# Layer 0's memory keys, tile 1's rows and the first feed-forward pass in another order

**Profiler page.** The page is one execution under the profiler, slowest core; times in us unless marked ns, Lnnn a source line. Parts: engine busy times, 40 slices in busy tenths (PEclk is TensorE's granted clock), DMA queues, the critical chain, the costliest instruction groups (busy, mean ns, idle before and its releaser), DMA issues.

```text
span 2110.4 us, 43919 instructions; the slowest of 8 cores (2084.7 to 2110.4 us)
## 1 busy us (share of the span) xinstructions
PE 1849.6 (88%) x15368; PEld 992.9 (47%) x15368; DVE 988.5 (47%) x2078; ACT 857.9 (41%) x1601; POOL 485.5 (23%) x532
## 2 busy tenths in 40 slices
PE   4567888899889999998978788888799999998998
PEld 2233434455445455454544445545444454544655
DVE  3444554644344455356644343423444543555544
ACT  2255442411324324423546667677543234222211
POOL 1121123011013223224431112223133232220110
PEclk8698998899989999998988898989999999999999
DMA  9733335897848767659772224465577877665992
GB/s 205 135 62 74 51 41 85 116 120 91 121 61 118 112 105 110 94 81 177 159 132 41 40 43 62 62 92 83 81 106 110 117 104 107 95 84 81 195 148 74
DMA packets 188172, 209.83 MB, mean 99 GB/s; under 512 B 13132, under 2 KB 125900, under 8 KB 187963
## 3 DMA queue, kind: packets, MB, share of 16 engines
q0 software_dynamic: 173152, 175.29, 59.5%
q1 hardware_dynamic: 14811, 31.74, 4.3%
HBM read 360.69 MB, written 20.51 MB: 181 GB/s over the span
## 4 chain that ended last, share of the span: by engine, by line
PE 73%; DVE 9%; ACT 7%; issue 6%; DMA 3%; ACTq 0%; DVEq 0%; POOL 0%; another core or an unknown queue 0%; SPq 0%; POOLq 0%
PE bank L779 30%; PE bank L795 14%; PE bank L694 3%; PE bank L1091 2%; PE bank L535 2%; DVE xn L1611 2%; PE bank L938 2%; PE bank L664 2%; PE bank L1024 2%; PE bank L757 2%; PE bank L1042 2%; DVE hT L1690 2%; ACT rstd L1191 2%; PE bank L1065 2%; PE bank L496 1%
## 5 line engine op out<-in xcount | busy, mean ns | idle before, releaser
L779 PE MATMUL bank<-xn,wgu 128*128 128x512 bf16 (+1 forms) x3520 | 670.6, 350 | 7.4 <-DVE xn L1611 4.1
L779 PEld LDWEIGHTS bank<-xn,wgu 128*128 128x128 bf16 x3520 | 312.6, 98 | 332.5 <-issue 21.4
L1690 DVE TENSOR_TENSOR hT<-bank,hT 128x512 f32<-128x512 f32 (+1 forms) x560 | 322.3, 606 | 131.4 <-PE bank L1091 64.4
L1822 DVE TENSOR_TENSOR aT<-bank,sg 128x512 bf16<-128x512 f32 (+1 forms) x220 | 133.8, 611 | 472.4 <-PE bank L779 261.8
L795 PE MATMUL bank<-aT,wdn 128*128 128x512 bf16 (+1 forms) x1760 | 339.2, 351 | 14.1 <-DVE hT L1690 12.0
L2310 POOL DMA_INDIRECT Vr<-cv,idx x128 | 124.8, 975 | 580.9 <-PE bank L694 281.9
L795 PEld LDWEIGHTS bank<-aT,wdn 128*128 128x128 bf16 x1760 | 156.3, 98 | 178.0 <-issue 25.3
L1311 ACT ACTIVATE sg<-bank 128x512 f32<-128x512 f32 (+1 forms) x220 | 116.3, 533 | 272.1 <-PE bank L779 267.4
L1547 ACT ACTIVATE PT<-bank,biasJ 128x512 bf16<-128x512 f32 (+3 forms) x320 | 179.1, 623 | 83.0 <-PE bank L1042 40.8
L2245 POOL DMA_DIRECT2D wgu<-w_gu x88 | 78.7, 901 | 362.6 <-PE bank L779 339.2
L1284 ACT ACT_TABLE_LOAD x55 | 70.6, 1283 | 172.2 <-DVE tmpS L1765 146.3
(11 more groups left out here) (281 smaller groups left out, 2193.8 us busy)
## 6 DMA issues: line engine op xcount, KB each, us to landing
wgu<-w_gu POOLq DMA_DIRECT2D x88, 512.0 KB, 11.5
wdn<-w_down POOLq DMA_DIRECT2D x20, 1024.0 KB
stg<-xp SPq DMA_DIRECT2D x16, 512.0 KB
y_p<-stg SPq DMA_DIRECT2D x16, 512.0 KB
wmkv<-w_mkv POOLq DMA_DIRECT2D x4, 1024.0 KB, 41.3
mks<-cmk POOLq DMA_DIRECT2D x16, 256.0 KB, 4.9
mvs<-cmv POOLq DMA_DIRECT2D x16, 256.0 KB, 4.4
Kr<-cmk POOLq DMA_DIRECT2D x16, 256.0 KB
```

Source lines behind the costliest of these rows:

```text
L779: mm = e.matmul(bk[:, 0:n], lhsT=WGU[l][s][:, kk, half, jj * 128:(jj + 1) * 128], rhs=xn[i][:, kk, :], start=kk == 0, stop=kk == 7)
L1690: e.tensor_tensor(out=hT[i][:, c, :], in0=B.t(key)[:, 0:n], in1=hT[i][:, c, :], op=ALU.add).then_inc(*B.drain(key))
L1822: e.tensor_tensor(out=aT[AT[p][i]][:, 2 * jb + jj, :], in0=B.t(key)[:, 0:n], in1=sg[SGS[(l, j, i)]][:, 0:n], op=ALU.mult).then_inc(*B.drai ...
```

**Old kernel.**

| stretch of core 0, us | TensorE busy, us | VectorE | ScalarE | granted clock | DMA share |
|---|---|---|---|---|---|
| 60 to 80 | 7.78 | 9.91 | 7.17 | 0.80 | 1.11 |
| 80 to 100 | 11.48 | 9.04 | 6.32 | 0.50 | 0.40 |
| 140 to 160 | 12.23 | 10.99 | 5.70 | 0.76 | 0.35 |
| 160 to 180 | 12.90 | 10.73 | 7.95 | 0.76 | 0.34 |
| 200 to 220 | 19.05 | 12.60 | 7.00 | 1.00 | 0.25 |
| 340 to 360 | 18.66 | 7.78 | 1.39 | 0.96 | 0.29 |
| 360 to 380 | 16.58 | 8.67 | 13.35 | 0.83 | 1.07 |
| 380 to 400 | 14.09 | 12.78 | 16.03 | 0.90 | 1.24 |
| 430 to 460 | 30.00 | 14.42 | 3.50 | 1.00 | 0.95 |

**Reference program.**

```python
def memory_kv(mem, g_mem, w_mem_kv, g_mem_k):          # mem: 256 rows x 1024
    k, v = jnp.split(rmsnorm(mem, g_mem) @ w_mem_kv, 2, axis=-1)
    k = rmsnorm(k.reshape(B, M, MEM_HEADS, MEM_HEAD_DIM), g_mem_k)      # 4 heads x 128
    return k, v.reshape(B, M, MEM_HEADS, MEM_HEAD_DIM)

# per layer l, in decoder()
z = rmsnorm(h, g_mix[l]) @ w_in[l]
z_tok, z_mem = z[..., :512], z[..., 512:]
tok, st = pool_mix(pool_prev[l], z_tok, w_pool[l], pool_scale[l])       # layer 0
qm = rmsnorm(z_mem.reshape(B, S, MEM_HEADS, MEM_HEAD_DIM), g_mem_q[l])
mo = mem_attention(qm, mem_k[l], mem_v[l]).reshape(B, S, MEM_WIDTH)
h = h + jnp.concatenate([tok, mo], axis=-1) @ w_out[l]
h = h + swiglu(rmsnorm(h, g_ffn[l]), w_gu[l], w_down[l])
if l == 0:
    k_new, v_new, logf_new = shared_kv(h, g_kv, w_kv, g_fox_k, w_fg, b_fg)
```

**Modification.** The memory keys of a unit come in four stages (project, scales, cast, keys); those of layer 1 lie a chunk of tile 0 apart, from chunk 2 on. Those of layer 0 have the sample rows' transposes, the next unit's projection and the sample's input projection between them. VectorE copies the rows of tile 1 ahead of the sample's pooled means, which move from before tile 0 into its first two chunks, and the copy of the sample's pooling state goes with them. Within a chunk, memory values, denominators and outputs come ahead of the head norm, and loads ahead of the pooled rows. The bank of the sample's memory values changes from 5 to 4. Tile 3's output projection is cut in two, with the sample's and the first two norms between. The first feed-forward pass takes the sample with tile 2, the second tiles 0, 1 and 3, so tile 0's input for the key projection moves from step 30/31 of the second pass to steps 49/50 of 51.

```diff
@@ -132,8 +132,8 @@
 GROUPS = [(0, 4), (4, 4), (8, 4), (12, 4), (16, 4), (20, 2)]
-PASSES = ((0, (4, 0)), (0, (1, 2, 3)), (1, (0, 1, 2)), (1, (3, 4)))
-AT = ({4: 0, 0: 1}, {1: 1, 2: 2, 3: 3}, {0: 1, 1: 2, 2: 3}, {3: 1, 4: 0})
+PASSES = ((0, (4, 2)), (0, (0, 1, 3)), (1, (0, 1, 2)), (1, (3, 4)))
+AT = ({4: 0, 2: 1}, {0: 1, 1: 2, 3: 3}, {0: 1, 1: 2, 2: 3}, {3: 1, 4: 0})
 NBLK = 11
@@ -368,7 +368,7 @@
     KTg = [sb("KTg%d" % i, [128, 4, 2, 128], BF16, a) for i in range(2)]
-    wS = [sb("wS0", [128, 8, 512], BF16, [place["xn0"]]), sb("wS1", [128, 8, 512], BF16, [place["Vr1"]]),
+    wS = [sb("wS0", [128, 8, 512], BF16, [place["xn2"]]), sb("wS1", [128, 8, 512], BF16, [place["Vr1"]]),
           sb("wS2", [128, 8, 512], BF16, [place["xn3"]])]
@@ -401,7 +401,9 @@
     OUT0 = {2: (0,), 3: (1,), 4: (2,), 5: (3,), 6: (4, 5), 7: (6, 7)}
-    MEM1 = {4: ("project", 2), 5: ("keys", 2), 6: ("project", 3), 7: ("keys", 3)}
+    MEM1 = {2: (("project", 2),), 3: (("scales", 2),), 4: (("cast", 2), ("project", 3)), 5: (("keys", 2), ("scales", 3)),
+            6: (("cast", 3),), 7: (("keys", 3),)}
+    NEXT0 = (0, 1, 3)
     BLOCKS = [[(c, kc) for c in range(4) for kc in range(4 * J + 4)] for J in range(4)]
@@ -596,7 +598,7 @@
                 kn = ("mns", n)
-                bk = B.take(SHORT, kn)
+                bk = B.take(MOVED, kn)
                 w.wait_ge(*B.empty(kn))
@@ -838,11 +840,7 @@
         norm(("mix", 0, 4))
-        memory_keys(0, 0)
         memory_project(0, 1)
-        memory_keys(0, 1)
-
-        w.wait_ge(T.sem("w0in"), 32)
         for hb in range(2):
@@ -853,6 +851,9 @@
             tr.then_inc(*B.full(key))
+        memory_keys(0, 0)
+
+        w.wait_ge(T.sem("w0in"), 32)
 
@@ -864,31 +865,33 @@
         in_proj(0, 4, w0in)
+        memory_keys(0, 1)
         norm(("mix", 0, 0))
...
                 chunk0(i, c)
+                if 3 <= g < 7:
+                    mem_values(0, i, g - 3)
                 if 1 <= g <= 4:
...
                     sample_memory_values(s0 - 2)
+                if i < 3 and g < 2:
+                    load(LOADS[7 + 4 * i + 2 * g:9 + 4 * i + 2 * g], EXTRA)
                 if i and g < 2:
...
                     pooled(i - 1, 2 * g + 1, EXTRA)
-                if i < 3 and g < 2:
-                    load(LOADS[7 + 4 * i + 2 * g:9 + 4 * i + 2 * g], EXTRA)
-                if g == 2 and i == 0:
+                if g == 3 and i == 0:
                     for g4 in range(4):
                         pooled(4, g4, EXTRA)
-                if 3 <= g < 7:
-                    mem_values(0, i, g - 3)
                 if i and g in OUT0:
...
                     norm(("mix", 0, i + 1))
-                if i == 0 and g in MEM1:
-                    (memory_project if MEM1[g][0] == "project" else memory_keys)(*UNITS[MEM1[g][1]])
+                for what, k in MEM1.get(g, ()) if i == 0 else ():
+                    if what in ("project", "keys"):
+                        (memory_project if what == "project" else memory_keys)(*UNITS[k])
                 if 2 <= g < 6:
@@ -914,10 +917,11 @@
         sample_memory_values(15)
-        out_proj(0, 3)
+        out_proj(0, 3, range(4))
         out_proj(0, 4)
+        norm(("ffn", 0, 2))
         norm(("ffn", 0, 4))
-        norm(("ffn", 0, 0))
+        out_proj(0, 3, range(4, 8))
 
@@ -971,7 +975,7 @@
             if u in (2, 4, 6):
-                norm(("ffn", 0, u // 2))
+                norm(("ffn", 0, NEXT0[u // 2 - 1]))
 
@@ -983,7 +987,7 @@
                 sample_queries((u - 5) // 2)
-            elif u == 31:
+            elif u == 50:
                 column_sums(0, ALL)
@@ -1288,7 +1292,7 @@
             if l == 0:
-                return B.filled(("ip", 0, 3, CHUNKS[7])) if i in (2, 3) else B.filled(("op", 0, 4, 7))
+                return B.filled(("ip", 0, 3, CHUNKS[7])) if i in (2, 3) else B.filled(("op", 0, 4 if i == 4 else 3, 7))
             if i == 3:
@@ -1333,18 +1337,24 @@
 
-        def memory_keys(k):
+        def memory_scales(k):
             l, mc = UNITS[k]
-            kt = ("mkt", l, mc)
             u = ("m", l, mc)
...
             e.activation(out=small[:, 8:12], in_=small[:, 4:8], func=AF.Exp, scale=-0.5).then_inc(*T.inc("krs", u))
+
+        def memory_cast(k):
+            u = ("m",) + UNITS[k]
             w.wait_ge(*T.at("kn", u))
...
                 w.wait_ge(*B.filled(("mkt",) + UNITS[k - 1]))
-            e.copy(out=kb16[:, :], in_=mout[("k", l, mc)][:, :]).then_inc(*T.inc("kb16", u))
+            e.copy(out=kb16[:, :], in_=mout[("k",) + UNITS[k]][:, :]).then_inc(*T.inc("kb16", u))
+
+        def memory_keys(k):
+            l, mc = UNITS[k]
+            kt = ("mkt", l, mc)
             w.wait_ge(*B.filled(kt))
@@ -1353,9 +1363,12 @@
         norm(("mix", 0, 4))
+        memory_scales(0)
+        memory_cast(0)
+        memory_project(1)
+        memory_scales(1)
         memory_keys(0)
-        memory_project(1)
-        memory_keys(1)
+        memory_cast(1)
 
@@ -1379,6 +1392,7 @@
             head_norm(0, 4, c)
+        memory_keys(1)
         norm(("mix", 0, 0))
@@ -1388,24 +1402,24 @@
                     pool_input(i, c)
+                if 3 <= g < 7:
+                    den(0, i, g - 3)
                 if 1 <= g <= 4:
                     head_rstd(0, i, CHUNKS[g - 1])
+                if i < 3 and g < 2:
+                    load(LOADS[7 + 4 * i + 2 * g:9 + 4 * i + 2 * g])
                 if i and g < 2:
...
                     pooled(i - 1, 2 * g + 1)
-                if i < 3 and g < 2:
-                    load(LOADS[7 + 4 * i + 2 * g:9 + 4 * i + 2 * g])
-                if g == 2 and i == 0:
+                if g == 3 and i == 0:
                     for g4 in range(4):
                         pooled(4, g4)
-                if 3 <= g < 7:
-                    den(0, i, g - 3)
                 if 2 <= g <= 4 and i < 3:
...
                     norm_rstd(("mix", 0, i + 1))
-                if i == 0 and g in MEM1:
-                    (memory_project if MEM1[g][0] == "project" else memory_keys)(MEM1[g][1])
+                for what, k in MEM1.get(g, ()) if i == 0 else ():
+                    {"project": memory_project, "scales": memory_scales, "cast": memory_cast, "keys": memory_keys}[what](k)
                 if g % 2:
@@ -1418,8 +1432,8 @@
         e.copy(out=stg_t(("psp",))[0:15, 0:512], in_=B.t(("zs", 2))[0:15, :]).then_inc(*B.drain(("zs", 2)))
+        norm(("ffn", 0, 2), xn_free(0, 2))
         norm(("ffn", 0, 4), xn_free(0, 4))
-        norm(("ffn", 0, 0), xn_free(0, 0))
 
@@ -1482,9 +1496,9 @@
             if u in (1, 3, 5):
-                squares(("ffn", 0, u // 2 + 1), xn_free(0, u // 2 + 1))
+                squares(("ffn", 0, NEXT0[u // 2]), xn_free(0, NEXT0[u // 2]))
             elif u in (2, 4, 6):
-                norm_rstd(("ffn", 0, u // 2))
+                norm_rstd(("ffn", 0, NEXT0[u // 2 - 1]))
 
@@ -1502,9 +1516,9 @@
                     head_norm(1, 4, c)
-            elif u == 30:
-                squares(("kv", 0), B.filled(("ip", 1, 4, 3)))
-            elif u == 31:
+            elif u == 49:
+                squares(("kv", 0), B.filled(("gu", 0, 21, 0, 1)))
+            elif u == 50:
                 column_rstd(0)
@@ -1956,10 +1970,6 @@
         norm(("mix", 0, 0))
-        for g in range(4):
-            pool_mean(4, g)
-        for g in range(4):
-            e.tensor_copy(out=zst[:, g, :].rearrange("p (b j) -> p b j", b=BPC), in_=zes[:, g, :, 9:24]).then_inc(*T.inc("zst", g))
 
@@ -1974,35 +1984,43 @@
                     pool_input(i, c)
+                if 3 <= g < 7:
+                    mem_output(0, i, g - 3)
                 if 1 <= g <= 4:
...
                     sample_memory_output(s0 - 2)
+                if i < 3 and g < 2:
+                    load(LOADS[7 + 4 * i + 2 * g:9 + 4 * i + 2 * g])
                 if g == 0 and i:
...
                     tail(i - 1)
-                if i < 3 and g < 2:
-                    load(LOADS[7 + 4 * i + 2 * g:9 + 4 * i + 2 * g])
-                if 3 <= g < 7:
-                    mem_output(0, i, g - 3)
+                if i == 0 and g < 2:
+                    pool_mean(4, 2 * g)
+                    pool_mean(4, 2 * g + 1)
+                if i == 0 and g == 1:
+                    for g4 in range(4):
+                        e.tensor_copy(out=zst[:, g4, :].rearrange("p (b j) -> p b j", b=BPC), in_=zes[:, g4, :, 9:24]).then_inc(*T.inc("zst", g4))
                 if g >= 5:
...
                     norm(("mix", 0, i + 1), ((0, 1), (2, 3, 4), (5, 6, 7))[g - 5])
-                if i == 0 and g in MEM1:
-                    (memory_project if MEM1[g][0] == "project" else memory_keys)(MEM1[g][1])
+                for what, k in MEM1.get(g, ()) if i == 0 else ():
+                    if what in ("project", "scales"):
+                        (memory_project if what == "project" else memory_keys)(k)
                 if g % 2:
                     sample_memory_keys(s0)
+        sample_memory_output(14)
```

(10 more changed lines are left out.)

**Estimate beforehand.** The prediction took in-order TensorE, waiting mostly for cast memory keys in layer 0's mixer, to set the time. Its terms 9 + 20 + 5 + 4 - 5 gave 33 us of gain, so 2075 us, between 2060 and 2093 us.

**After the run.** Faster: a run takes 1.7% less time than it did.

The changed kernel takes 2073.99 us (median of 4 runs, lowest 2070.14) where the kernel before takes 2108.89 us (median of 4, 2104.76 to 2111.39). The ratio is 0.983 with a 95% interval of 0.9802 to 0.9858. The medians lie 34.9 us apart. Some runs, here the one of 2123.38 us, took longer with the four cores of one die at a lower granted clock; they are in the medians and not in the ratios.

The account below looks back on a forecast made before the run.

Parts of the forecast that it names:

- The start: Before tile 0's first chunk: work put between layer 0's key stages wins back 9 of 13.6 us of TensorE waits.
- Tile 0's mixer: Layer 0's mixer, tile 0: without waits for layer 1's keys and tile 1's rows, 20 of 22.8 us return.
- Tiles 1 to 3: Layer 0's mixer: the bank of the sample's values and earlier mem-output may save 2 us per tile, together 5.
- The feed-forward: Layer 0's feed-forward: half an output projection covers norms, gaining 4 us; tile 0's late scaled key input costs 5 us.
- The rival: Tile 0: VectorE and ScalarE chains set its pace, 14 us return, later parts cost 22 us: 2116 us; slower 0.02.

**Why the prediction was right, and the step of it that was wrong.**

The forecast was 2075 us from 33 us of gain; measured were 2073.99 us and 34.9 us. The main cause is that TensorE no longer waits for the cast memory keys. Before, four such waits took 30.1 us between 40 and 420 us; after, one of 1.0 us is left. With the four stages of layer 1's keys put back together, and nothing else, two waits of 18.1 us in all returned, tile 0's mixer grew from 57.6 to 74.9 us, the end of the mixer (the start of tile 3's output projection) fell back 16.7 us and the kernel took 2089.46 us. That is about half of the 31.5 us that the change gains up to there, and by the ratios to the kernel before, 0.9885 against 0.983, 12 of the 36 us of the whole. With the start alone put back, layer 0's two waits returned, 13.6 us, and the end of the mixer fell back 7.4 us. Together that is some three quarters of the gain, if the two add. A part of each is not the wait itself but the lower clock that TensorE was granted: with layer 1's keys together tile 0's waits grew by 13.4 us in all and its length by 17.3 us. TensorE takes its instructions in order, so a transpose that waits for ScalarE's cast holds back the chunk behind it, which needed nothing from the cast. The Trainium skill, page "PSUM — Partial Sum Buffer", section "Engine vs sequencer instructions", says that "MATMULs start and complete in program order"; the trace agrees: before the change TensorE sat idle for 10.51 us, issued the four transposes at 163.85 us, and tile 1's first chunk followed at 165.29 us, with two small groups of the sample between.

The steps, one by one:

- **The start: 9 us forecast, 11.1 us measured at tile 0's first chunk.** Right in kind, and the size is a balance: of 13.6 us of waits 1.0 us is left, but TensorE now waits 4.5 us for VectorE in the sample's input projection. With the start put back alone the first chunk came at 87.0 instead of 74.9 us, but the mixer ended only 7.4 us later. Seven of eight cores of the changed kernel now wait 2.0 to 2.9 us for tile 1's rows to arrive by DMA, a wait that no core had with the later start; tile 1 gives back 1.9 us more, by the clock. The prediction did not ask what the earlier start would run into.
- **Tile 0's mixer: 20 us of 22.8 forecast, 21.2 us measured** (78.8 to 57.6 us). The cause was right, the size partly luck. The waits for layer 1's keys and for tile 1's rows went, but two came that were not foreseen, 5.2 us for VectorE (1.0 before) and 2.0 to 2.9 us for rows on seven cores, so TensorE's waits in tile 0 fell by 17.9 us only, from 33.0 to 15.1. The other 3.3 us came from the granted clock, 0.78 before and 0.81 to 0.87 after. The rows ahead of the pooled means carry 6.8 us: with the means back in front, the 6.2 us wait returned and tile 0 took 64.4 us.
- **Tiles 1 to 3: 5 us of gain forecast from the bank and the earlier memory output; they lost 1.6 us together.** This is the step that failed. The bank does pay, but in tile 0: with the sample's memory values back in bank 5, and nothing else, tile 0 took 62.9 instead of 57.6 us, as tile 1's norm sums and the sample's scores then wait 2.8 and 5.7 us for VectorE. So part of what was booked to the keys in tile 0 needs the bank as well. In tiles 1 to 3 the 1.2 us waits for ScalarE that go are replaced by waits of 1.2 us for VectorE. Tile 1's waits added up to 7.9 us before and to 7.5 to 8.2 us after, so there was nothing for it to gain, and it got 3.0 us longer.
- **Tile 1's loss is the granted clock.** On the slowest core tile 1 took 59.8 us at a clock of 0.88, before 56.3 us at 0.95, with waits of TensorE that add up to 8.1 and 7.9 us. In the kernel with layer 1's keys together, one program gave tile 1 in 55.0 us at 0.98 on one core and in 60.1 us at 0.88 on the next, with 46.62 and 52.27 us of TensorE busy in the same 307 matmuls. With the next tile's rows back behind the pooled rows all eight cores took 57.2 to 58.0 us at 0.93, with about the same waits; the whole time changed by nothing that can be measured. What decides between the two levels on a core was not isolated.
- **The feed-forward: 4 us of gain at the turn, 5 us of cost at the end, forecast as -1 us net.** The turn is the stretch from tile 3's output projection to the end of the first down projections. It got 4.3 us shorter than before the change, but not for the reason given, that half an output projection covers the waits of the norms: TensorE's waits there grew from 10.9 to 12.1 us, and the gain is its clock, 0.86 before and 0.89 to 0.93 after. That number was luck. With the feed-forward order put back alone, 1.8 us at the turn were lost and 3.7 us in the rest of the two passes won, and the key projection started at 929.5 against 928.6 us; kernels of the same order differ by 2 to 3 us in each of these stretches, so only the small net is firm. The cost at the end was right in kind: VectorE needs 3.24 us, not 5, for the scaled rows, and TensorE waits 2.23 us for VectorE before its last down projections. How much of the 4.3 us the order carries stays open: with it undone the turn took 70.3 us, and the kernels that keep it took 66.7 to 68.5 us.
- **The sum came out closer than its terms.** Against the stretches before and after, the terms missed by about +2 (start), +1 (tile 0), -7 (tiles 1 to 3) and +4 us (feed-forward: 4.3 us gained and 1.2 us lost, against -1), and they cancelled. Undone one at a time, layer 1's keys, the start, the means and the bank move the mixer's end by 16.7, 7.4, 5.1 and 6.6 us, 35.8 us in all, where the whole change moved it by 31.5 us: the parts do not simply add.
- **The rival**, that VectorE and ScalarE pace tile 0 and only 14 us come back, did not happen, but its shadow is in the trace: TensorE of the changed kernel waits 5.2 us for VectorE at the end of tile 0, and still does with the means, the feed-forward or the order of the rows put back.

**What to carry to other kernels.**

When an in-order engine asks for another engine's result right behind the work that starts it, cut that chain into its stages and put a chunk of independent work between every two; the wait in the trace is a first price for it. Here 18.1 us of waits for the keys cost 16.7 us of mixer, but as a balance: a 5.2 us wait for VectorE hid behind them, and the lower clock cost tile 0 some 4 us. Compare the repeated unit of a loop with its neighbours: one that is 22 us longer names what can be had. Then look for what sits behind it, since the engine that was waited for is the next limit, and a shared bank turns its lateness into waits in places that have nothing to do with it. An earlier start is worth less than its own microseconds when the data behind it have not landed yet: 12.1 us here became 7.4. And set a stretch's waits beside its length before and after: where the two do not move together, the clock has.

**What the runs showed of the hardware that was not expected.**

One program, on one chip in one run (the changed kernel with layer 1's keys together), ran tile 1's mixer in 55.0 us on four cores and in 60.1 us on the other four. Its waits were nearly alike, 8.4 us in all on core 0 and 7.8 us on core 1, so the slower core waited less; the granted clock differed, 0.98 to 0.88. In the timeline the difference is one level for a few microseconds at a time: eight chunk matmuls (128x512) last 1.89 us in full and 3.62 us at half. Here is the chunk that follows the second row load of tile 1 on the two cores, core 0 first:

```profile
166.63 1.89 PE L537 MATMUL bank<-xn,w0in 128*128 128x512 bf16 x8
```

```profile
168.99 3.62 PE L537 MATMUL bank<-xn,w0in 128*128 128x512 bf16 x8
```

On both, three waits of 1.14, 1.10 and 0.8 us came just before, so a clock that falls after such short gaps on one core may stay up on another. The Trainium skill, page "TensorE: Matmul & The Clock Gate", section "What's actually happening", says that the default state is throttled and activity releases the throttle, at two rates, 1.2 and 2.4 GHz; the two durations agree, at a ratio of 1.9. Differences of up to 5 us in one tile are therefore read from all cores, not from the slowest.
